# A hybrid encoder layer on eight cores: VectorE's first list reordered, F tables by three products, and four FFN weights in SBUF of their own

### Which function is being tuned?

```python
def reference(x, ...):
    h = rms_norm(x, mix_norm_pre)
    proj = h @ w_in                       # 1024 -> value 512 | gate 512 | u 512
    c = conv_val * jax.nn.sigmoid(conv_gate)
    c = depthwise_conv(c, ...)            # width 31
    c = jax.nn.silu(layer_norm(c, ...))
    # bidirectional S5: 32 groups of 16 channels, 64 complex states, one scan
    # per direction, real(states * C) + D*u, then gelu and a GLU
    s = s5_mixer(u, ...)
    mixed = jnp.concatenate([c, s], axis=-1) @ w_out
    x = x + rms_norm(mixed, mix_norm_post)
    h = rms_norm(x, ffn_norm_pre)
    f = (jax.nn.silu(h @ w_gate) * (h @ w_up)) @ w_down      # hidden 2816
    return x + rms_norm(f, ffn_norm_post)
```

### What does the change do?

- VectorE's first list: `rstd_diagonals(0)` and `low_x(11)` now come ahead of `real_products(0)`, and the low parts of x and w are spread differently among the products. The S5 matrices on TensorE move one step later (`E_AT`), and so does the second broadcast of row norms (`BC_AT`).
- The F tables take three multiplications and two subtractions per quarter in place of four and two. GpSimd makes the sums and differences of C once, and VectorE a sum of powers.
- The first four FFN weights leave the ring: they are loaded to `first_ffn` (2 MB) once the variance of the convolution is ready, and split by ScalarE around the GLU and by GpSimd.
- The mixed product does the second token tile by halves of its columns; the squares for the second norm are summed by halves.

```diff
-E_AT = (10, 12, 14, 16)
+E_AT = (11, 13, 15, 17)
-BC_AT = (10, 15, 23, 27)
+BC_AT = (10, 16, 23, 27)
...
-    stream += [("w", n) for n in range(W_VG, NW)]
+    stream += [("w", n) for n in range(W_VG, NW) if not W_FFN <= n < W_FFN + RING]
...
+            def load_first_ffn():
+                sp.wait_ge(s["var_ready"], 1)
+                for n in range(RING):
+                    sp.dma_start(first_ffn[:, n, :], w_units[W_FFN + n]).then_inc(first_ffn_landed[n], 16)
...
         def f_tables(engine, link_, q):
-            link_(engine.tensor_tensor(re, pa(0), co(0), ALU.mult), False)
-            crossed_re = link_(engine.tensor_tensor(across, pa(1), co(1), ALU.mult), False)
+            first = link_(engine.tensor_tensor(both, pa(2), co(0), ALU.mult), False)
+            link_(engine.tensor_tensor(re, pa(1), co(1), ALU.mult), False)
             link_(engine.tensor_tensor(im, pa(0), co(2), ALU.mult), False)
-            crossed_im = link_(engine.tensor_tensor(beside, pa(1), co(0), ALU.mult), False)
...
-            link_(engine.tensor_tensor(re, re, across, ALU.subtract), False)
+            link_(engine.tensor_tensor(re, both, re, ALU.subtract), False)
...
-            link_(engine.tensor_tensor(im, im, beside, ALU.subtract))
+            link_(engine.tensor_tensor(im, im, both, ALU.subtract))
...
+            pool.tensor_tensor(cc[:, 2], cc[:, 0], cc[:, 1], ALU.subtract).then_inc(s["c_sums"], 1)
+            pool.wait_ge(s["c_sums"], 1)
+            pool.tensor_tensor(cc[:, 1], cc[:, 0], cc[:, 1], ALU.add).then_inc(s["c_sums"], 1)
...
             place_z(0)
+            split_hi(W_FFN)
             for k in range(CT):
+                if k == 2:
+                    split_hi(W_FFN + 1)
+                    split_hi(W_FFN + 2)
                 act.wait_ge(s["glu_ready"], 2 * (k // 2) + 2)
...
             load_table(ACT.Sqrt, 14)
+            split_hi(W_FFN + 3)
...
-                if n == 0:
-                    for i in (W_FFN, W_FFN + 1):
-                        split_hi(i)
-                act.wait_ge(s["rows_added"], 2 * n + 2)
-                act.activation(sinks[n], xb[:, n, :], ACT.Square, accum_out=ssq[:, 8 + n:9 + n])\
-                    .then_inc(s["row_squares"], 1)
+                for a in range(2):
+                    act.wait_ge(s["rows_added"], 2 * n + a + 1)
+                    act.activation(sinks[n][:, a * 512:(a + 1) * 512], xb[:, n, a * 512:(a + 1) * 512], ACT.Square,
+                                   accum_out=ssq[:, 8 + 2 * n + a:9 + 2 * n + a]).then_inc(s["row_squares"], 1)
...
-            for i in range(W_FFN + 2, W_FFN + RING):
-                split_hi(i)
...
+            rstd_diagonals(0)
+            low_x(11)
             real_products(0)
+            low_x(12)
             imaginary_products(0)
-            low_x(11)
+            low_w(5)
+            low_x(13)
             real_products(1)
+            low_w(6)
             imaginary_products(1)
-            rstd_diagonals(0)
-            low_w(5)
-            low_x(12)
-            low_w(6)
+            low_x(14)
             low_w(7)
-            low_x(13)
             own_and_right_rstd()
+            low_x(15)
             scale_u(0)
             real_products(2)
-            low_x(14)
+            low_x(16)
             imaginary_products(2)
             rstd_diagonals(1)
-            low_x(15)
-            low_x(16)
+            low_x(17)
             real_products(3)
-            low_x(17)
+            low_x(18)
             imaginary_products(3)
             powers_for_f()
-            low_x(18)
             doubled_powers(range(0, LEVELS + 1))
             low_x(19)
             scale_u(1)
...
             def mixed_product(units, ready, tile_made):
...
+                for a in range(2):
                     for i, k, act_ in units:
...
+                        last = product(1, i, k, act_, a)
+                        if a == 1:
                             last.then_inc(direct_done(i)[0], 1)
+                    if tile_made and a == 0:
+                        last.then_inc(s["mixed_half"], 1)
```

More of the change, by code:

```diff
@@ L171, in hybrid_encoder @@
         tmp = sb("tmp", [P, NT, D], F32, fscope)
+        first_ffn = sb("first_ffn", [P, RING, D], F32, fscope)
         fscope.close()
@@ L186, in hybrid_encoder @@
         u_own = sb("u_own", [P, G, OC])
-        pf = sb("pf", [P, 2, G, CH])
+        pt = sb("pt", [P, GQ, H, CH])
+        pf = sb("pf", [P, 3, G, CH])
         qr_t = sb("qr_t", [P, LEVELS + 1, G])
@@ L192, in hybrid_encoder @@
         heads = sb("heads", [P, 2, G, OC // RUN])
-        pt = sb("pt", [P, GQ, H, CH])
         near = sb("near", [P, 2, G, NEAR])
@@ L241, in hybrid_encoder @@
         raw_used = sems("raw_used", RAW)
+        first_ffn_landed = sems("first_ffn_landed", RING)
         whi_done, split_done, used = sems("whi_done", RING), sems("split_done", RING), sems("used", RING)
@@ L249, in hybrid_encoder @@
             u_own_in st_ready st_evac folded sig_done c_done c_stored taps_in conv_pe conv_done mean_ready dev_done
-            sq_done var_ready lstd_ready norm_done silu_done powers_made powers_laid run_scanned run_zero run_laid
+            sq_done var_ready lstd_ready norm_done silu_done powers_made powers_laid run_scanned run_zero run_laid c_sums
             heads_made d_made f_ready y_ready z_done zt_ready z_placed glu_ready gate_done s_done
-            xb_landed gp_in mixed_ready mix_std x1_std tmp_made rows_added x1_ready part_ready
+            xb_landed gp_in mixed_ready mixed_half mix_std x1_part x1_std tmp_made rows_added x1_ready part_ready
             tp2_ready hi2_done lo2_done silu_h hid_made hid_hi_done down_ready ffn_std out_stored"""
@@ L394, in _ @@
                                   lambda: load_shifts(3), *(lambda j=j: load_toeplitz(j) for j in range(CH))),
-                      ("w", 19): (load_residual,)}
+                      ("w", 15): (load_first_ffn,), ("w", 19): (load_residual,)}
             for n, units in enumerate((w_units, x_units)):
@@ L471, in fold_unit, with weight_source @@
                      (qr_f, qi_f) if pair else None)
+        def weight_source(i):
+            return first_ffn[:, i - W_FFN, :] if W_FFN <= i < W_FFN + RING else raw[:, place["w", i] % RAW, :]
         def low_part(engine, i):
-            n = place["w", i]
             engine.wait_ge(whi_done[i % RING], splits(i))
-            engine.tensor_tensor(w_lo[:, i % RING, :], raw[:, n % RAW, :], w_hi[:, i % RING, :].bitcast(F32),
+            engine.tensor_tensor(w_lo[:, i % RING, :], weight_source(i), w_hi[:, i % RING, :].bitcast(F32),
                                  ALU.subtract).then_inc(split_done[i % RING], 1)
@@ L487, in f_tables @@
             re, im = (place_[:, ri, g0:g0 + GQ, :].rearrange("p g (j h) -> p g j h", j=CH) for ri in range(2))
-            beside = t1[:].rearrange("p a g n -> p (a g n)").rearrange("p (g j h) -> p g j h", g=GQ, j=CH)
-            across = pt[:].rearrange("p g h j -> p (g h j)").rearrange("p (g j h) -> p g j h", g=GQ, j=CH)
-            link_(engine.tensor_tensor(re, pa(0), co(0), ALU.mult), False)
-            crossed_re = link_(engine.tensor_tensor(across, pa(1), co(1), ALU.mult), False)
+            both = pt[:].rearrange("p g h j -> p (g h j)").rearrange("p (g j h) -> p g j h", g=GQ, j=CH)
+            first = link_(engine.tensor_tensor(both, pa(2), co(0), ALU.mult), False)
+            link_(engine.tensor_tensor(re, pa(1), co(1), ALU.mult), False)
             link_(engine.tensor_tensor(im, pa(0), co(2), ALU.mult), False)
-            crossed_im = link_(engine.tensor_tensor(beside, pa(1), co(0), ALU.mult), False)
-            engine.wait_ge(s["dve_chain"], crossed_re)
-            link_(engine.tensor_tensor(re, re, across, ALU.subtract), False)
-            engine.wait_ge(s["dve_chain"], crossed_im)
-            link_(engine.tensor_tensor(im, im, beside, ALU.subtract))
+            engine.wait_ge(s["dve_chain"], first + 1)
+            link_(engine.tensor_tensor(re, both, re, ALU.subtract), False)
+            engine.wait_ge(s["dve_chain"], first + 2)
+            link_(engine.tensor_tensor(im, im, both, ALU.subtract))
         @block.gpsimd
@@ L517, in _ @@
                 pool.tensor_copy(ccq[half, 1, :, d], cc[half, 2]).then_inc(s["cq_ready"], 1)
+            pool.wait_ge(s["cq_ready"], 5)
+            pool.tensor_tensor(cc[:, 2], cc[:, 0], cc[:, 1], ALU.subtract).then_inc(s["c_sums"], 1)
+            pool.wait_ge(s["c_sums"], 1)
+            pool.tensor_tensor(cc[:, 1], cc[:, 0], cc[:, 1], ALU.add).then_inc(s["c_sums"], 1)
+            pool.wait_ge(s["c_sums"], 2)
             pool.tensor_tensor(dd[:], dd[:], ident[0:H, 0:H].unsqueeze(1).broadcast_to([H, G, H]), ALU.mult)\
@@ L548, in split_hi @@
             def split_hi(i):
-                n = place["w", i]
-                act.wait_ge(raw_landed[n % RAW], 16 * (n // RAW + 1))
+                if i < W_FFN + RING:
+                    act.wait_ge(first_ffn_landed[i - W_FFN], 16)
```

(60 more changed lines are left out.)

### Where does the old version spend its time?

The page is one execution under the profiler, slowest core; times in us unless marked ns, Lnnn a source line. Parts: engine busy times, 40 slices in busy tenths (PEclk is TensorE's granted clock), DMA queues, the critical chain, the costliest instruction groups (busy, mean ns, idle before and its releaser), DMA issues.

```text
span 498.4 us, 7972 instructions; the slowest of 8 cores (482.9 to 498.4 us)
## 1 busy us (share of the span) xinstructions
PE 457.9 (92%) x3192; PEld 375.7 (75%) x3192; DVE 257.6 (52%) x571; ACT 220.4 (44%) x366; POOL 176.2 (35%) x92
## 2 busy tenths in 40 slices
PE   7999299998899998998986969999999999999995
PEld 4446288877789776775635639999999999988884
DVE  5459999961658999998995143221111121100004
ACT  3737165649968231123602246444333444444332
POOL 2400000000000031010000033778888878899880
PEclk9888588887878898999998998999999999999999
DMA  8989272596761139869345263356555655567622
GB/s 225 251 212 246 87 208 90 171 227 150 233 190 55 44 111 264 267 141 264 122 137 202 84 218 121 120 180 188 184 175 177 197 176 191 189 186 211 201 81 84
DMA packets 47877, 85.49 MB, mean 172 GB/s; under 512 B 23824, under 2 KB 27600, under 8 KB 47584
## 3 DMA queue, kind: packets, MB, share of 16 engines
q1 hardware_dynamic: 45248, 75.35, 51.1%
q10 hardware_dynamic: 2592, 9.64, 7.2%
HBM read 78.58 MB, written 6.39 MB: 170 GB/s over the span
## 4 chain that ended last, share of the span: by engine, by line
PE 68%; DVE 15%; DMA 10%; ACT 3%; issue 1%; SPq 1%; POOL 0%; ACTq 0%; DVEq 0%
PE ps L1352 45%; PE ps L1514 4%; PE ps L1409 3%; PE ps L1535 3%; DMA u_sb<-u_scratch 3%; PE ps L1477 2%; DMA raw<-in_x_units 2%; DMA raw<-in_w_units 2%; PE ps L1584 2%; DMA rows<-in_x_rows 2%; PE ps L1451 2%; PE ps L1657 1%; DVE t L432 1%; PE ps L1602 1%; DVE t L435 1%
## 5 line engine op out<-in xcount | busy, mean ns | idle before, releaser
L477 POOL TENSOR_TENSOR w_lo<-raw,w_hi 128x1024 fp32r<-128x1024 f32 x66 | 158.9, 2429 | 109.0 <-ACT w_hi L553 109.0
L1352 PE MATMUL ps<-t_hi,w_hi 128*128 128x256 f32 x352 | 100.0, 284 | 0.0
L1352 PE MATMUL ps<-t_lo,w_hi 128*128 128x256 f32 x352 | 99.6, 283 | 0.0
L1352 PE MATMUL ps<-t_hi,w_lo 128*128 128x256 f32 x352 | 99.6, 283 | 0.0
L553 ACT ACTIVATE w_hi<-raw 128x1024 fp32r<-128x1024 f32 x66 | 67.1, 1052 | 32.1 <-PE ps L1352 27.3
L1352 PEld LDWEIGHTS ps<-t_hi,w_hi 128*128 128x128 f32 x352 | 67.5, 192 | 0.1
L1352 PEld LDWEIGHTS ps<-t_hi,w_lo 128*128 128x128 f32 x352 | 67.6, 192 | 0.0
L1352 PEld LDWEIGHTS ps<-t_lo,w_hi 128*128 128x128 f32 x352 | 67.6, 192 | 0.0
L1333 DVE TENSOR_TENSOR act_t<-act_t,ps 128x256 f32<-128x256 f32 x22 | 9.3, 421 | 99.6 <-ACT act_t L813 99.6
L527 POOL MEMSET x_run<- 64x256 f32 x2 | 1.1, 562 | 152.0 <-ACT u_st L597 152.0
L1352 PE MATMUL ps<-x_hi,w_hi 128*128 128x512 f32 x96 | 43.9, 457 | 0.0
(11 more groups left out here) (275 smaller groups left out, 802.1 us busy)
## 6 DMA issues: line engine op xcount, KB each, us to landing
raw<-in_w_units SPq DMA_DIRECT2D x87, 512.0 KB, 4.3
rows<-in_x_rows ACTq DMA_DIRECT2D x16, 512.0 KB, 5.8
raw<-in_x_units SPq DMA_DIRECT2D x15, 512.0 KB, 6.5
u_scratch<-u_st SPq DMA_DIRECT2D x16, 256.0 KB, 3.4
u_sb<-u_scratch SPq DMA_DIRECT2D x16, 256.0 KB, 5.3
taps_sb<-in_conv_taps SPq DMA_DIRECT2D x1, 2048.0 KB, 12.9
m_sb<-t_scratch SPq DMA_DIRECT2D x8, 256.0 KB, 6.5
shifted_first<-c_scratch SPq DMA_DIRECT2D x12, 142.0 KB, 3.3
```

Source lines behind the costliest of these rows:

```text
L477: engine.tensor_tensor(w_lo[:, i % RING, :], raw[:, n % RAW, :], w_hi[:, i % RING, :].bitcast(F32), ALU.subtract).then_inc(split_done[i % ...
L1352: last = pe_.matmul(o, l, r, start=start and n == 0, stop=stop and n == 2)
```

### How fast was the old version?

| | |
|---|---|
| time, median of 3 runs | 496.44 us (495.85 to 502.44) |
| profiled execution, its own time | 500.22 us |
| span of its slowest core (core 3) | 498.4 us, mean granted TensorE clock 0.917 |
| span of core 6 | 493.2 us, clock 0.956 |
| spans of the other six cores | 482.9 to 492.7 us |
| busy on core 3: PE, DVE, ACT, POOL | 92%, 52%, 44%, 35% |
| PE busy on core 3, 49 to 65 us | 6.55 of 16 us, clock 0.61 |
| PE busy on core 3, 293 to 306 us | 8.71 of 13 us, clock 0.87 |

### What happened to the run time?

New time over old: 0.985, so faster.

| | before | after |
|---|---|---|
| time, median | 496.14 us (495.44 to 502.44, 4 runs) | 488.66 us (486.47 to 490.84, 4 runs) |
| ratio after / before | | 0.985, 95% interval 0.981 to 0.989 |
| profiled execution, span of its slowest core | 498.4 us | 489.0 us |
| first state round starts, median of 8 cores | 105.7 us | 103.3 us |
| S5 GLU starts, median of 8 cores | 262.0 us | 261.5 us |

The change saves 7.5 us. The table already says where: up to the S5 GLU the cores stand 0.5 us better in the median and 1.5 in the mean (262.4 and 260.9), and the stage between the GLU and the FFN is 5.8 to 7.1 us shorter on seven cores and 4.6 on core 7, whose granted clock was 0.86 there.

A forecast was written before the change was run, and what follows sets the result against it. It took u's scaling, store and load to bound the first state round, and ScalarE's wait for an FFN weight to delay the FFN. 496.4 - 3.5 - 6 = 487 us, range 481.5 to 492.

The forecast's parts named there:

- The part ahead of the FFN: From the mixed product's end to the FFN's start, 13.8 us: with the weights there about 7.5 us is left, gaining 6 us.
- the front: Projection to first state round: lighter DMA traffic while u is stored and loaded (3.79 and 8.34 us) gains 3.5 us.
- The early hole: TensorE's 12.28 us before the rstd product: projection steps 11 to 19 run some 10 us earlier, then TensorE waits again.
- the chain does not pass through TensorE: Ahead of the first state round: block 1 of u, scaled, stored and loaded back at 108.1 us, sets the start.
- The F tables at nothing: One 1.2 us operation in six off each quarter; later ones run while the convolution waits for transfers, so nothing counted.
- The rest of the FFN: After the FFN's start: it is TensorE's own time and should not move.

### Why was the prediction right, and which term was off?

The forecast was 487 us (481.5 to 492) for a kernel that took 496.4; it measured 488.7, 7.5 us less than before in place of 9.5. The part ahead of the FFN gave slightly more than its 6 us, the front less than its 3.5.

**The main cause: ScalarE no longer stands at a weight transfer ahead of the residual's squares.** The forecast gave the part ahead of the FFN 6 us. It measured 6.7 in the median: from the start of the S5 GLU to the last transpose ahead of the FFN the cores took 33.1 to 34.4 us before and 27.3 after (29.3 on one core with a granted clock of 0.86). With this part alone, on two chips on which the kernel before took 505.8 and 502.2 us, every core at a clock of 0.93 or more in this stage took 27.3 us. Before, the timelines of VectorE (first line) and ScalarE on core 6 read:

```profile
282.05 1.41 DVE L1312 SCALAR_TENSOR_TENSOR xb<-tmp,rstd,xb 128x512 f32<-128x512 f32 x2
...
285.15 1.06 ACT L553 ACTIVATE w_hi<-raw 128x1024 fp32r<-128x1024 f32 x1 [3.78 <-DMA raw<-in_w_units]
288.25 1.06 ACT L553 ACTIVATE w_hi<-raw 128x1024 fp32r<-128x1024 f32 x1 [2.04 <-DMA raw<-in_w_units]
289.21 1.04 ACT L791 ACTIVATE z_ch<-xb 128x1024 f32<-128x1024 f32 x1
```

VectorE has added the rows of the first tile by 283.46 us. Their squares (the last line) start at 289.21, 5.75 us later, behind the splits of two weights that could only be loaded once the mixed product had freed ring slots. After, on the same core:

```profile
262.13 1.05 ACT L570 ACTIVATE w_hi<-first_ffn 128x1024 fp32r<-128x1024 f32 x1
...
267.37 2.00 ACT L570 ACTIVATE w_hi<-first_ffn 128x1024 fp32r<-128x1024 f32 x2
...
272.36 1.04 ACT L570 ACTIVATE w_hi<-first_ffn 128x1024 fp32r<-128x1024 f32 x1
...
280.08 0.63 ACT L812 ACTIVATE z_ch<-xb 128x512 f32<-128x512 f32 x1 [1.47 <-DVE xb L1334]
```

All four splits lie in ScalarE's idle time around the GLU. The Trainium skill, page "Perfetto Trace Analysis", section "Per-engine timelines", calls ScalarE, VectorE and GpSimd strict FIFO; this trace agrees, with 3.78 and 2.04 us of idle time at the weights, 1.69 of the first and all of the second while the squares behind them had their data.

**How that gain divides.** With only the weights moved the stage took 28.4 us, with only the halves 35.3 to 37.1, with both 27.3. The first two are of cores with a mean clock of 0.92 or more, on a chip of their own; before, the median of the eight cores was 34.0. So the weights bring 5.6 us, and the halves 1.1 more, but only once the weights are out of the ring: alone they made the stage 1.3 to 3.1 us longer. They free the ring's slots later, and the second weight's split started 24.1 us after the GLU in place of 22.6, which is 1.5 us of it.

**The early hole closes and comes back.** The forecast said that the 12 us in which TensorE waited for VectorE would go, and that TensorE would then wait for u to be stored and loaded. It did, by 7.4 to 9.8 us on the eight cores. With the wait for u's second block taken out, on a chip on which the kernel before took 503.0 us, the first state round started at 93.9 us in the median for 103.3 and the GLU 6.5 us earlier: the round trip of u holds the front.

**The term that was mis-sized: 3.5 us for the front.** In the pair of kernels forecast, the cores reach the GLU 0.5 us earlier in the median (262.0 and 261.5) and 1.5 in the mean. The last core to reach it does so 5.6 us earlier (272.2 and 266.6), but that is one core of one execution each, of 500.2 and 490.8 us, further apart than the medians. The forecast took 3.5 us for lighter traffic while u is stored and loaded. That step failed in part: from the load's issue to the round it took 5.4 us in the median for 8.8, but the store went from 3.8 to 6.2 us, because ScalarE, which paces the row transfers, runs ahead with TensorE and issues three of them between 87 and 95 us on core 6, whose store ran until 97.4. With those transfers earlier on all cores and no other edit, on that same chip, the store took 2.5 us, the round started 3 us earlier and the GLU 4 us earlier. The Trainium skill, page "DMA: Bandwidth & Descriptors", section "Issuing engines are not separate DMA queues", says that transfers started by ScalarE and SyncE run on the same 16 engines and interleave; the trace agrees, with 6.2 and 2.5 us for one and the same store.

**What the forecast left out: the clock.** It gave one number for the front, from the chain of core 6, where TensorE waited 2.23 us for u. On five of the eight cores of the same trace TensorE had no wait ahead of the first state round, so "the chain does not pass through TensorE" did not hold there. Over 72 cores of nine traces, the reordered list brings the round 0.3 us forward where the granted clock from 60 to 90 us is 0.85 and over, and 3.3 us (108.2 to 104.9) where it is lower. On two chips with many such cores the kernel with only the list, the step numbers and the F tables took 496.9 and 495.3 us, one execution of each, which is 6.3 and 3.8 us under the lowest time of the kernel before there. The mean start of the GLU over the same 72 cores moved by 1.8 us (263.7 to 261.8). So the front can be worth more on such chips, by an amount that these runs don't settle.

**The F tables at nothing.** The forecast counted nothing for them, since the convolution would be waiting. That holds on core 6: VectorE's idle time ahead of the convolution's deviations, which start when TensorE's mean is ready, went from 2.01 to 7.25 us. It does not hold on every core. On core 2, before and after:

```profile
225.24 1.99 PE L1595 MATMUL ps<-cv,mean_w 128*128 128x256 f32 x8 [1.69 <-ACT cv L739]
229.80 1.41 DVE L1160 TENSOR_TENSOR cv<-cv,ps 128x256 f32<-128x256 f32 x4 [0.22 <-DVE t L436]
...
225.79 1.99 PE L1625 MATMUL ps<-cv,mean_w 128*128 128x256 f32 x8 [1.69 <-ACT cv L756]
227.82 1.41 DVE L1182 TENSOR_TENSOR cv<-cv,ps 128x256 f32<-128x256 f32 x4 [4.87 <-PE ps L1625]
```

Before, the mean was ready at 227.23 us and VectorE came 2.57 us later. It was late by 0.5 us or more on 3 of the 8 cores of this trace and on 24 of the 40 of the five traces with the tables and the list of before, by 0.96 us on average over the 40; with the new tables and list it was late on none of the 48 cores of six traces. From the deviations to the GLU it was 34.8 to 35.8 us on all eight cores before, so such a delay reaches the GLU. The tables were not run without the reordered list, so how much of this microsecond is theirs stays open; they are the only part of the front that takes operations off VectorE.

**The rest of the FFN did not move**, as forecast: from the last transpose to the end it was 193.1 to 193.3 us on every core, before and after.

### What carries over to other kernels?

When a shared ring feeds an engine that works its list in order, look at what stands behind each wait for the ring: here two splits that nobody needed for another 12 to 15 us held up a 1 us sum on the critical path, and 2 MB of buffer of their own bought 5.6 us. A restructuring that frees buffers later (the halves) can be a loss before that and a gain after it, so test it on top too and not only alone. A chain read on one core speaks for that core: look at the same wait on all eight before a term is put at nothing. And when an early hole is closed, follow the data path behind it and ask which engine paces the transfers beside it: the engine that may now run ahead issues its transfers earlier, into the one that counts.

### What was not expected of the hardware?

- One and the same store of u (4 transfers of 256 KB) was over 2.5 us after the scaling in the median with no row transfer issued beside it, and 6.2 us after it with two or three of 512 KB issued around it on every core.
- With TensorE idle for 9 us and busy only for the tail of the product before, the granted clock of core 0 read 0.50 from 98 to 104 us after the change; the first round's 16 products then took 3.78 us where 1.95 us was the time of a later round. So the moved hole costs its restart again, as the first one did (on the same core 2.07 us for the norm product, 1.05 after the change).
- The granted clock in the projection differs between cores of one execution, 0.81 on some and 1.00 on others. With VectorE's list of before, the first state round started 5.1 us later on the cores under 0.85, and TensorE never waited for u there.
